# Narrow stationary operands in four column quarters for the state-space matmuls of a hybrid encoder layer

**Trace summary.** The page is one execution under the profiler, slowest core; times in us unless marked ns, Lnnn a source line. Parts: engine busy times, 40 slices in busy tenths (PEclk is TensorE's granted clock), DMA queues, the critical chain, the costliest instruction groups (busy, mean ns, idle before and its releaser), DMA issues.

```text
span 1727.4 us, 22133 instructions
## 1 busy us (share of the span) xinstructions
PE 1590.4 (92%) x9146; PEld 987.1 (57%) x9146; DVE 686.4 (40%) x843; ACT 411.1 (24%) x445; POOL 166.0 (10%) x129
## 2 busy tenths in 40 slices
PE   5999999999999989998999998898988988989986
PEld 5989899888999989874343332322422323323221
DVE  6766887889798446432111111011111201110111
ACT  4445444573434534431000010010000100100000
POOL 0453340002454000000000000000000000000000
PEclk9999999999899999998999999999999999999998
DMA  8683335533556655596999999999999999999996
GB/s 300 198 198 98 122 99 140 178 98 128 154 161 177 192 195 183 187 366 253 427 427 426 426 427 428 428 427 427 427 427 428 428 428 427 427 428 427 427 427 265
DMA packets 157326, 528.46 MB, mean 306 GB/s; under 512 B 43953, under 2 KB 54577, under 8 KB 107457
## 3 DMA queue, kind: packets, MB, share of 16 engines
q1 hardware_dynamic: 157248, 527.37, 78.9%
HBM read 522.09 MB, written 5.18 MB: 305 GB/s over the span
## 4 chain that ended last, share of the span: by engine, by line
PE 67%; DMA 23%; DVE 6%; ACT 2%; issue 1%; SPq 1%; DVEq 0%; ACTq 0%
DMA buf<-in_w 22%; PE acc L798 16%; PE acc L541 9%; PE acc L543 9%; PE acc L542 9%; PE acc L792 8%; PE mis L752 3%; PE acc L768 3%; PE mis L671 2%; DVE wlo L1095 2%; PE mis L617 2%; PE mis L634 2%; ACT whi L862 1%; PE mis L628 1%; PE mis L666 1%
## 5 line engine op out<-in xcount | busy, mean ns | idle before, releaser
L798 PE MATMUL acc<-buf,gT 128*64 128x512 f32 x2048 | 475.4, 600 | 41.0 <-DMA buf<-in_w 40.0
L798 PEld LDWEIGHTS acc<-buf,gT 128*64 128x64 f32 x2048 | 133.0, 136 | 368.1 <-issue 240.0
L1095 DVE TENSOR_TENSOR wlo<-raw,whi 128x2048 fp32r<-128x2048 f32 x100 | 234.9, 2349 | 172.1 <-ACT whi L862 170.6
L862 ACT ACTIVATE whi<-raw 128x2048 fp32r<-128x2048 f32 x100 | 191.4, 1914 | 326.7 <-PE acc L543 319.5
L792 PE MATMUL acc<-buf,hT 128*64 128x512 f32 x1024 | 234.1, 599 | 28.4 <-DMA buf<-in_w 18.5
L541 PE MATMUL acc<-xh,whi 128*128 128x256 f32 x640 | 184.7, 289 | 6.8 <-DVE wlo L1095 6.8
L542 PE MATMUL acc<-xl,whi 128*128 128x256 f32 x640 | 182.7, 286 | 0.0
L543 PE MATMUL acc<-xh,wlo 128*128 128x256 f32 x640 | 182.7, 285 | 0.0
L792 PEld LDWEIGHTS acc<-buf,hT 128*64 128x64 f32 x1024 | 69.8, 137 | 171.8 <-issue 124.1
L1438 DVE TENSOR_TENSOR hid<-sgm,acc 128x512 f32<-128x512 f32 x16 | 11.0, 688 | 339.0 <-PE acc L798 339.0
L1417 DVE TENSOR_TENSOR xo<-acc,xo 128x1024 f32<-128x1024 f32 x64 | 78.4, 1224 | 150.5 <-PE acc L768 150.5
(11 more groups left out here) (267 smaller groups left out, 1986.1 us busy)
## 6 DMA issues: line engine op xcount, KB each, us to landing
buf<-in_w SPq DMA_DIRECT2D x384, 1024.0 KB, 26.3
raw<-in_w_in SPq DMA_DIRECT2D x64, 1024.0 KB, 5.3
raw<-in_w_out SPq DMA_DIRECT2D x16, 1024.0 KB, 5.1
raw<-in_w_attn_up SPq DMA_DIRECT2D x8, 1024.0 KB, 5.4
raw<-in_w_ssm_up SPq DMA_DIRECT2D x8, 1024.0 KB, 4.9
Tm<-lag_scratch SPq DMA_DIRECT2D x64, 64.0 KB, 2.2
raw<-in_w_glu SPq DMA_DIRECT2D x4, 1024.0 KB, 5.1
x<-in_x SPq DMA_DIRECT2D x2, 1024.0 KB, 6.9
```

The source lines that it names most:

```text
L798: ins = mm(acc[64 * h:64 * h + 64, int(w == "w3")], gT[:, 2 * k + i, SLOTS * e2:SLOTS * e2 + SLOTS], b[:, 1024 * i + 512 * h:1024 * i + 51 ...
L862: a(whi[:, n % SPL], raw[:, n % RAW], ACT.Copy).then_inc(hi_ready, 1)
L1095: tt_(wlo[:, n % SPL], raw[:, n % RAW], whi[:, n % SPL].bitcast(F32), ALU.subtract).then_inc(lo_ready, 1)
```

**Timings so far.**

| what | before |
|---|---|
| the three runs, median | 1731.42 us |
| the profiled execution, own time | 1729.24 us |
| its span | 1727.4 us |
| mean granted TensorE clock | 0.983 |
| PE, DVE, ACT, POOL busy | 1590.4, 686.4, 411.1, 166.0 us |
| DMA moved; rate in slices 20 to 39 of 40 | 528.46 MB; 427 or 428 GB/s |
| 384 expert loads of 1 MB | 402.7 MB |
| PE waits ended by DVE: first units, the second w_ssm_up unit, first Tm | 6.8, 5.7, 1.1 (DMA) us |

**Reference program.**

```python
def s5_direction(ug, lam_re, lam_im, log_dt, b_re, b_im, c_re, c_im, reverse):
    ...
    bu_re = jnp.einsum('gnp,bsgp->bsgn', bb_re, ug)
    bu_im = jnp.einsum('gnp,bsgp->bsgn', bb_im, ug)
    ...
    _, _, h_re, h_im = lax.associative_scan(
        combine, (a_re_s, a_im_s, bu_re, bu_im), reverse=reverse, axis=1)
    return (jnp.einsum('gpn,bsgn->bsgp', c_re.astype(jnp.float32), h_re)
            - jnp.einsum('gpn,bsgn->bsgp', c_im.astype(jnp.float32), h_im))
...
    for l in range(DEPTH):
        xn = rmsnorm(x, norm1[l])
        x = x + hybrid_mixer(xn, ...)     # projections, attention, state space, GLU, merge, w_out
        xn2 = rmsnorm(x, norm2[l])
        x = x + hier_moe(xn2, ...)        # 16 SwiGLU experts, top 2 of 4 in 1 of 4 groups
```

**Change tried.** In the state-space steps the operands change places: U, the chunk states H and C become stationary operands of 32 columns, written to the 32 output partitions of one column quarter of the array each, and the built matrices (WT, V, Tm, Z) are the moving operands of 128 columns. The results come out as rows, so ScalarE copies them to SBUF (`rowt`, `yr`), TensorE turns them back with transposes, and they are copied or added from there. The copy of H into the zero-padded `hb` goes. H of the backward direction is stored in time order. Tm has two buffers and its loads are issued two units earlier. The first two blocks of w_ssm_up are interleaved, and some steps are moved by a unit.

```diff
-UNITS = [(b, ku) for b, blk in enumerate(BLOCKS) for ku in range(blk[2])]
+B_SS = INDEX["SS", 0]
+UNITS = ([(b, ku) for b, blk in enumerate(BLOCKS[:B_SS]) for ku in range(blk[2])]
+         + [(B_SS, 0), (B_SS + 1, 0), (B_SS, 1), (B_SS + 1, 1)]
+         + [(b, ku) for b, blk in enumerate(BLOCKS) if b > B_SS + 1 for ku in range(blk[2])])
...
-OTA, OTB = 46, 49
+OTA, OTB = 47, 49
 C0 = 51
 
 LATER = {INDEX["V", 0]: 33, INDEX["GA", 3]: 51}
-SCAN = {n: 3 for n in range(32, 39)} | {n: 1 for n in range(40, 46)} | {47: 3, 50: 2}
+SCAN = {n: 3 for n in range(33, 39)} | {n: 1 for n in range(40, 46)} | {46: 2, 50: 3, 51: 3}
...
-        Tm = at("Tm", "A4", 0, [P, 2 * PC, STEPS * GP])
-        hb = at("hb", "A4", 4 * K1, [P, 2, 2, PC, 2 * CHUNKS])
+        Tm = [at("Tm0", "GB", 4 * K1, [P, 2 * PC, STEPS * GP]), at("Tm1", "A4", 0, [P, 2 * PC, STEPS * GP])]
+        rowt = at("rowt", "A1", 12 * K1 + 512, [P, 384])
+        yr = at("yr", "A1", 14 * K1 + 512, [P, 256])
...
-            both = [[HD, 2], [PAIRS, 2], [1, PAIRS]]
             ar = view(pw, 16 * GRP, [[PAIRS, 2], [0, 2], [1, PAIRS]])
             ai = view(a8, 0, [[2 * PAIRS, 2], [PAIRS, 2], [1, PAIRS]])
             t0, t1 = (view(steps, 4 * PAIRS * k, [[2 * PAIRS, 2], [PAIRS, 2], [1, PAIRS]]) for k in range(2))
             for i in range(i0, i1):
-                cur = view(H, 64 * (i + 1), both)
-                link(e.tensor_tensor(t0, ar, view(H, 64 * i, both), ALU.mult))
-                link(e.tensor_tensor(t1, ai, view(H, 64 * i + PAIRS, [[HD, 2], [-PAIRS, 2], [1, PAIRS]]), ALU.mult))
+                to = HD + 64 * (CHUNKS - 2 * i)
+                cur = view(H, 64 * (i + 1), [[to - 128, 2], [PAIRS, 2], [1, PAIRS]])
+                link(e.tensor_tensor(t0, ar, view(H, 64 * i, [[to, 2], [PAIRS, 2], [1, PAIRS]]), ALU.mult))
+                link(e.tensor_tensor(t1, ai, view(H, 64 * i + PAIRS, [[to, 2], [-PAIRS, 2], [1, PAIRS]]), ALU.mult))
                 link(e.tensor_tensor(cur, cur, t0, ALU.add))
...
-                ch, odd = divmod(n - C0 - 3, 2)
+                ch, odd = divmod(n - C0 - 1, 2)
                 if 0 <= ch < NPC and not odd:
                     if ch == 0:
                         sp.wait_ge(k_stored, 16 * 15)
+                        sp.wait_ge(sc_done, HEADS)
+                    elif ch == 1:
                         sp.wait_ge(o_turned, 2)
                     else:
-                        sp.wait_ge(out_done, ch)
+                        sp.wait_ge(out_done, ch - 1)
                     for s in range(STEPS):
-                        sp.dma_start(Tm[GP * s:GP * s + GP],
+                        sp.dma_start(Tm[ch % 2][GP * s:GP * s + GP],
                                      kd[:, 2 * PC * ch:2 * PC * (ch + 1), 7 - s:15 - s].rearrange("p g m q -> p g (m q)")
-                                     ).then_inc(t_in, 16)
+                                     ).then_inc(t_in[ch % 2], 16)
...
+                if A0 <= n <= A0 + NA + 1 and n > A0:
+                    pe.wait_ge(rows_out, n - A0)
                 i = n - A0 - 1
                 if 0 <= i < NA:
                     d, ch = i % 2, i // 2
                     pe.wait_ge(wt_ready, i + 1)
                     if i == 0:
                         pe.wait_ge(u_back, 16 * STEPS)
-                    else:
-                        pe.wait_ge(s_out, i)
-                    for j in range(PC):
-                        for ri in range(2):
-                            ins = mm(view(mis, 1024 + (2 * j + ri) * 64, [[1, 64]]), WT[:, ri, j],
-                                     view(U, 2 * (PC * ch + j) * CHUNKS, [[1, 64]]), start=True, stop=True)
+                    for g2 in range(2):
+                        for j in range(PC):
+                            ins = mm(view(mis, 1024 + 64 * g2, [[P, 2], [1, 64]], 32 * j, 32),
+                                     U[:, 2 * (PC * ch + j) + g2],
+                                     view(WT, j * P + 64 * g2, [[PC * P, 2], [1, 64]]), start=True, stop=True)
                     ins.then_inc(in_done, 1)
                 i = n - A0
                 if 0 <= i < NA:
@@ -627,13 +635,24 @@
                         for j in range(PC):
                             ins = nc.tensor.transpose(view(mis, (ri * PC + j) * P, [[1, P]]), V[d][:, ri, j], ident[:])
                     ins.then_inc(v_turned, 1)
+                    for ri in range(2):
+                        for j in range(PC):
+                            ins = mm(view(mis, 1024 + 256, [[1, P]], 32 * j, 32),
+                                     view(cbd[d], (ri * PC + j) * 32, [[1, 32]]), V[d][:, ri, j],
+                                     start=ri == 0, stop=ri == 1)
+                    ins.then_inc(lag_done, 1)
+                i = n - A0 - 1
+                if 0 <= i <= NA:
                     if i:
                         pe.wait_ge(k_out, i)
-                    for j in range(PC):
+                    if i > 1:
+                        pe.wait_ge(s_out, i - 1)
+                    if i < NA:
+                        ins = nc.tensor.transpose(view(mis, 1536 + 256, [[1, P]]), rowt[:, 256:384], ident[:])
+                    if i:
                         for ri in range(2):
-                            ins = mm(view(mis, 1536 + 32 * j, [[1, 32]]), V[d][:, ri, j],
-                                     view(cbd[d], (ri * PC + j) * 32, [[1, 32]]), start=ri == 0, stop=ri == 1)
-                    ins.then_inc(lag_done, 1)
+                            ins = nc.tensor.transpose(view(mis, 1536 + P * ri, [[1, P]]), rowt[:, P * ri:P * ri + P], ident[:])
+                    ins.then_inc(rows_turned, 1)
...
-                    pe.wait_ge(t_in, 16 * STEPS * (ch + 1))
-                    pe.wait_ge(hb_ready, ch + 1)
+                    pe.wait_ge(t_in[ch % 2], 16 * STEPS * (ch // 2 + 1))
                     for d in range(2):
                         pe.wait_ge(z_ready[d], ch + 1)
                     if ch == 0:
+                        pe.wait_ge(scan_done, 1)
                         pe.wait_ge(o_ready, 1)
-                    if ch == 1:
-                        pe.wait_ge(o_ready, 2)
-                    if ch >= 2:
-                        pe.wait_ge(y_out, ch - 1)
-                    bank = 512 * (ch % 2)
-                    for g in range(2 * PC):
-                        mm(view(mis, bank + 32 * g, [[1, 32]]), Tm[:, g],
-                           U[:, 2 * PC * ch + g], start=g == 0, stop=False, skip_group_check=True)
-                    for j in range(PC):
+                    else:
+                        pe.wait_ge(yr_out, ch)
+                    for r in range(2):
+                        for t in range(4):
+                            mm(view(mis, P * r, [[1, P]], 32 * t, 32), U[:, 2 * PC * ch + 4 * r + t], Tm[ch % 2][:, 4 * r + t],
+                               start=True, stop=False)
                         for d in range(2):
                             for ri in range(2):
-                                ins = mm(view(mis, bank + 64 * j, [[1, 64]]), Z[d][:, ri, j], hb[:, ri, d, j],
-                                         start=False, stop=d == 1 and ri == 1, skip_group_check=True)
+                                for t in range(4):
+                                    j, g2 = 2 * r + t // 2, t % 2
+                                    ins = mm(view(mis, P * r, [[1, P]], 32 * t, 32),
+                                             view(H, d * (HD + 64) + PAIRS * ri + PC * ch + j, [[64, CHUNKS]], 64 * g2, 64),
+                                             view(Z[d], (ri * PC + j) * P, [[1, P]], 64 * g2, 64),
+                                             start=False, stop=d == 1 and ri == 1)
                     ins.then_inc(out_done, 1)
+                ch, odd = divmod(n - C0 - 1, 2)
+                if 0 <= ch < NPC and not odd:
+                    pe.wait_ge(yr_out, ch + 1)
+                    if ch == 0:
+                        pe.wait_ge(o_ready, 1)
+                    else:
+                        pe.wait_ge(y_out, ch)
+                    for r in range(2):
+                        ins = nc.tensor.transpose(view(mis, 512 + P * r, [[1, P]]), yr[:, P * r:P * r + P], ident[:])
+                    ins.then_inc(y_turned, 1)
...
-                i = n - A0 - 1 - LAG
-                if 0 <= i < NA:
-                    d, ch = i % 2, i // 2
-                    act.wait_ge(in_done, i + 1)
-                    for g2 in range(2):
-                        o = (view(H, 64 + PC * ch, [[1, PC], [PAIRS, 2], [64, CHUNKS]], 64 * g2, 64) if d == 0 else
-                             view(H, HD + 64 * 32 + PC * ch, [[1, PC], [PAIRS, 2], [-64, CHUNKS]], 64 * g2, 64))
-                        ins = a(o, view(mis, 1024 + 32 * g2, [[128, PC], [64, 2], [1, CHUNKS]], 64 * g2, 64), ACT.Copy)
-                    ins.then_inc(s_out, 1)
-                    own(s_out)
                 i = n - A0 - LAG
                 if 0 <= i < NA:
                     act.wait_ge(v_turned, i + 1)
```

(77 more changed lines are left out.)

**After the run.** Faster: a run takes 2.6% less time than it did.

The changed kernel takes 1684.74 us (median of 4 runs, 1683.6 to 1687.11) where the kernel before takes 1730.72 us in the runs beside it: a ratio of 0.9737 with a 95% interval of 0.9721 to 0.9754, 46 us less. The profiled execution has a span of 1685.3 us, 42.1 us less.

What follows compares the result with a forecast made beforehand. TensorE was taken to bound the input and output stretches. Terms of 35, 22, 5.7 and 1.1 us plus some slow clock gave about 64 us less; 22 us returned as waits left 42: about 1689 us, range 1665 to 1722.

Steps and rivals of the forecast that it cites:

- The main cause: In input and output steps: four column quarters overlap and 32-column loads fit under the records, which now cost about 0.107 us.
- its other side: Quarters don't overlap: output steps grow 28 us over 8, input steps 5 us over 16; about 1757 us, chance of slower 0.11.
- The price of a record: In input and output steps: 0.03 us a record with four overlapping quarters, estimated from the expert row's 0.23 us.
- The input step: Input stretch: about 0.9 us plus 0.33 for three transposes, 2.2 us less a step, 35 us over 16.
- The output step: Output stretch: 80 records in 2.4 us plus 0.22 for two transposes, 2.7 us less a step, 22 over 8.
- 1.1 us for Tm: TensorE's wait for Tm, 1.1 us, should go, with some slow clock behind it.
- The wait of the second w_ssm_up unit: At the second w_ssm_up unit: TensorE's 5.7 us wait should go, with some slow clock behind it.
- The giving back: Input and output stretches: VectorE, left 8% and 2% of slack, gives back some 22 us as new waits of TensorE.

**Why the prediction was right, and where its terms were off.**

The forecast was 1689 us, 42 us less than before, out of 64 us taken off TensorE and 22 us given back as new waits. Measured were 1684.7 us, 46 us less by the medians and 42.1 by the spans.

**The main cause holds.** The gain comes from four column quarters of the array at work at the same time. With all products of the input steps put into one quarter, with the same loads and columns, 16 records took 1.86 us instead of 0.57, and the mixer reached its output steps 29.9 us later, 14.1 us later even than the kernel before. With the records of each step ordered quarter after quarter, the kernel took 1744.7 us. Narrow operands without the overlap are a loss; the forecast had named that as its other side, at 1757 us. The Trainium skill, "TensorEngine Tiling (Array Packing)", Key Properties, says that different tiles can load weights and multiply in parallel, and its table under Theoretical Speedup gives up to 4 times for a dimension of at most 32; the trace agrees, with 3.3 times.

**The price of a record** was forecast as 0.03 us for four quarters from the 0.23 us of an expert record on halves; it measured 0.036 in the input step and 0.035 in the output step. That term was right in kind and about a sixth too low.

**The input step** was to be 2.2 us shorter; its period fell from 9.85 to 8.13 us, 1.72 less. Besides the record price, the term left out what it costs to go from wide to narrow operands and back: with the two narrow groups put side by side the period fell by another 0.27 us. The same page of the Trainium skill, Key Properties, says that a change of the tiling mode drains the TensorE; the gaps of 0.17 to 0.35 us in the weight loads at those places fit it.

**The output step** was to be 2.7 us shorter. From one to the next (two weight units and a step) it is 14.7 to 15.5 us now and was 16.87. Where nothing holds it up, at 14.73 us, it is 2.1 us shorter. The rest, up to 0.8 us a step, is VectorE: from the third on each output step starts 0.10 to 0.11 us after VectorE has finished the Z that it needs. The first step made up for that: 8.8 us at a clock of 0.61 before, 2.8 us now; with what followed at a low clock, 4.9 us of the stretch's gain are of the clock. The forecast's 22 us for this stretch and its 1.1 us for Tm stand against 18.7 measured from the first output step to the w_ssm_up units.

**The wait of the second w_ssm_up unit**, 5.7 us, went as forecast, and 7.9 us came: with the order of those units alone undone the kernel took 1692.6 us, 7.9 more than 1684.7.

**The giving back** was forecast as 22 us because VectorE would be nearly full. New waits of about that size came, but from three places, of which only one fits that cause.

- V, in the input steps: 35 us were expected before the give-back; the shorter steps brought about 26 (15 periods of 1.72 us). Two new waits for V, 7.8 us, and 1.8 us of lower clock behind the longer one (0.55 from 198 to 202 us) took most of the difference to the 17.2 us that arrived. These waits are not VectorE's own load: when GpSimd did two operations for each V instead of six, they vanished, VectorE's operations went from about 1.5 back to 0.69 us, and the kernel took 1675.2 us. VectorE and GpSimd build alternate V, and the shorter step moved the two builds on top of each other.
- Z, in the output steps: gaps of 3.0 us in all. There VectorE is busy 106.35 of 110 us, nearly full as the forecast had it. Part of that is again the two builders side by side: four to six of the six operations of a Z build take 1.4 to 1.7 us beside GpSimd's. They did so before the change too, but there TensorE came to each of these steps later than Z was done.
- A low half of a weight unit, ahead of the output steps: 4.3 us, with the clock at 0.63 for the 9 us behind it. VectorE comes late there after twelve operations of the scan, six of them 1.1 to 1.3 us long instead of 0.29, beside GpSimd's build of Z. Before the change eight stood there, six of them as slow, and TensorE did not wait. That the four more, put there by the change's own schedule, make the wait was read from the trace and not tried.

The Trainium skill, "SBUF — State Buffer", says under "Who interferes with whom" that a DVE instruction with two SBUF inputs contends with a GpSimd instruction that reads SBUF, and under "SBUF: two separate sides" that whichever of the two starts first has the shared port pair for the whole instruction while the other blocks. The trace agrees on who meets whom; on the amount it is milder: alone the two take 0.69 and 1.10 us, which would make 1.79 us a pair, and the pairs start 1.51 us apart (VectorE's at 192.55 and 194.06 us), some 1.69.

So the total landed 4 us from the measured one, in part by luck. Stretch by stretch the trace shows 53 us of gain (26 from the input steps, 18.7 from the output steps, 7.9 from the unit order) and 11 us of loss (some 9 from V, 1.3 between the last input and the first output step, 0.4 behind). But these sums hide waits against each other. Counted by themselves, the new waits and the low clock behind them are about 20 us (9.6 for V, 3.0 for Z, 4.3 and an estimated 3.2 of clock for the weight unit: 8.6 us of work at 0.63), so the gain before them is about 62. In it the two kinds of steps brought 13 us less than forecast (0.5 us too much over 16 input steps, 0.6 over 8 output steps), and things that had no price in the sum made most of it up: 4.9 us of low clock gone from the output steps, 2.2 us behind the w_ssm_up wait, and 3.0 us of a wait in the attention stretch that fell from 4.3 to 1.3 us. And the 22 us were a judgement from VectorE's slack and not a sum of waits; that the size came out is no proof of its cause.

**What to carry to other kernels.**

A small float32 product with a 128-column stationary operand took 0.107 us a record here, with 32 moving columns as with 64; turned round, with the narrow side stationary and four of them spread over the column quarters in the innermost loop, it took a third of the time for as many records, and with the transposes that turn the rows back an input step still went from 9.85 to 8.13 us, its weight unit included. Keep the quarters alternating (runs of four records were harmless, runs of eight were not), and keep products of one operand shape together. Then look at the helpers: when TensorE's step gets shorter, builders on VectorE and GpSimd that used to take turns may collide, and that shows as operations of twice their usual length. And where the profile gives "issue" as the reason of a gap, compare its end with the ends of all operations that the step waits for.

**What the runs showed of the hardware.**

- Order within the quarters: in groups of four records of one quarter 16 records took 0.60 us (0.57 alternating two by two); 32 records in groups of eight took 2.50 us against 1.05 (the first with operands of 128 rows, the second with 64). Other lengths were not measured.
- One quarter alone takes 0.117 us a record of 128 moving columns in float32, about what a record with a 128-column stationary operand took whatever its 32 or 64 columns (0.107).
- With 12 more turns between 128-row and 64-row narrow operands a step of 80 records took 5.1 us more, 10.8 us; that is no less than 80 records of one quarter alone would take (9.4 us, an estimate from 0.117 us each), so nothing of the overlap was left.
- VectorE tensor_tensor operations of 128x512 float32 took 0.69 us alone and 1.4 to 1.7 us beside those of GpSimd, which took 1.4 to 1.6 us instead of 1.1 to 1.3.
- A wait of 1.07 us ahead of the first output step was followed by a stretch at clock 0.61, so that 48 records took 8.8 us where they take 5.3 otherwise.
